# Half of the gate's columns summed on VectorE as rows, with new banks and places for the compressed sums

**Trace summary.** How to read it: one execution, slowest core, us unless ns; L and a number is a source line. 1 busy time by engine, 2 the same in 40 slices (tenths; PEclk the granted TensorE clock), 3 DMA queues, 4 the chain that set the end, 5 groups by cost and what they waited for, 6 DMA issues and landing times.

```text
span 136.8 us, 2094 instructions; the slowest of 8 cores (134.6 to 136.8 us)
## 1 busy us (share of the span) xinstructions
PE 118.7 (87%) x740; PEld 80.0 (58%) x740; DVE 106.5 (78%) x257; ACT 84.0 (61%) x156; POOL 9.6 (7%) x22
## 2 busy tenths in 40 slices
PE   3702379999998699999999999999999999899990
PEld 1101347788775588888885456467655567563450
DVE  3859749888977994799999995485727999993292
ACT  3398655567538838700113599797996799867300
POOL 6500000000000000000000000000029300000000
PEclk9999999999999999999999999999999999999999
DMA  4899999999999999999999720299999999991003
GB/s 40 218 243 313 363 326 341 329 323 357 322 342 308 355 346 334 331 340 336 345 321 335 271 91 0 36 323 273 309 314 318 307 347 293 268 393 53 0 0 79
DMA packets 6699, 36.06 MB, mean 263 GB/s; under 512 B 929, under 2 KB 1313, under 8 KB 3490
## 3 DMA queue, kind: packets, MB, share of 16 engines
q1 hardware_dynamic: 6530, 35.81, 81.0%
q10 hardware_dynamic: 160, 0.13, 0.4%
HBM read 35.68 MB, written 0.26 MB: 263 GB/s over the span
## 4 chain that ended last, share of the span: by engine, by line
DMA 32%; DVE 30%; ACT 15%; PE 8%; issue 7%; SPq 6%; DVEq 0%; ACTq 0%
DMA a_raw<-w_a 16%; DMA kv_raw<-w_kv 15%; DVE lru_h L655 7%; DVE sc_sb L755 3%; DVE sc_sb L745 3%; PE ps L1056 3%; DVE cmp_x L667 2%; ACT lru_d L392 2%; ACT lru_d L397 2%; SPq L240 2%; ACT lru_x L398 2%; ACT kv_hi L375 1%; DVE lru_x L645 1%; SPq L229 1%; PE ps L1020 1%
## 5 line engine op out<-in xcount | busy, mean ns | idle before, releaser
L883 PE MATMUL ps<-h_hl,a_hi 128*128 128x512 f32 x96 | 26.3, 414 | 1.0 <-ACT h_hl L358 1.0
L593 DVE CUSTOM_DVE_ANT_0 ada_w<-ada_w,c_b,cols_sb 128x1024 f32<-128x1024 f32 x16 | 19.9, 1282 | 4.7 <-DMA ada_w<-ada 4.6
L883 PEld LDWEIGHTS ps<-h_hl,a_hi 128*128 128x128 f32 x96 | 18.2, 197 | 5.6 <-ACT h_hl L358 1.4
L866 PE MATMUL ps<-ident,xt 128*128 128x128 f32 x32 | 6.9, 338 | 10.4 <-DVE xt L581 7.1
L345 ACT ACTIVATE a_hi<-a_raw 128x768 fp32r<-128x768 f32 x8 | 6.8, 845 | 13.8 <-DMA a_raw<-w_a 11.6
L866 PEld LDWEIGHTS ps<-ident,xt 128*128 128x128 f32 x32 | 4.5, 168 | 14.7 <-issue 6.8
L905 PE MATMUL ps<-kv_hi,h_hl 128*128 128x512 f32 x32 | 12.6, 393 | 0.0
L906 PE MATMUL ps<-kv_hi,h_hl 128*128 128x512 f32 x32 | 12.5, 389 | 0.0
L883 PE MATMUL ps<-h_hl,a_lo 128*128 128x512 f32 x48 | 12.3, 392 | 0.0
L319 POOL TENSOR_TENSOR lru_c<-lru_c,lru_h 128x512 f32<-128x512 f32 x4 | 5.4, 1378 | 95.9 <-ACT lru_c L434 95.9
L655 DVE SCALAR_TENSOR_TENSOR lru_h<-lru_x,cols_sb,lru_h 128x512 f32<-128x512 f32 x16 | 10.7, 748 | 0.0
(11 more groups left out here) (207 smaller groups left out, 227.6 us busy)
## 6 DMA issues: line engine op xcount, KB each, us to landing
ada_w<-ada SPq DMA_DIRECT2D x7, 1024.0 KB, 16.6
w<-w SPq DMA_DIRECT2D x2, 2048.0 KB, 30.8
gate_w<-gate_w SPq DMA_DIRECT2D x4, 1024.0 KB, 16.8
out_w<-w_o SPq DMA_DIRECT2D x4, 1024.0 KB, 22.7
a_raw<-w_a SPq DMA_DIRECT2D x8, 384.0 KB, 16.8
q_w<-w_q SPq DMA_DIRECT2D x2, 1072.0 KB, 26.0
xt<-x_rows SPq DMA_DIRECT2D x4, 512.0 KB, 7.8
kv_raw<-w_kv SPq DMA_DIRECT2D x2, 1024.0 KB, 20.2
```

The source lines that it names most:

```text
L593: v.tensor_tensor_reduce(out=r[:, part], in0=r[:, part], in1=c_b[:], scale=0.5, scalar=b_col[:, part, k:k + 1], op0=ALU.mult, op1=ALU.add, ...
L866: last = flip(bank(B_T[k % 2])[:, t * P:(t + 1) * P], xt[:, t, k * P:(k + 1) * P], ident[:])
L883: return mm(dst, w[k % A_HL][:, m * P:(m + 1) * P], h[:, k, :], start=start, stop=stop)
```

**Old kernel.**

- median of 3 runs: 138.7 us (138.52 to 138.75)
- profiled execution, its own time: 138.78 us
- its span (slowest core): 136.8 us, the cores 134.6 to 136.8
- granted TensorE clock: 1.0 of full speed, in nearly all of the run
- busy PE / DVE / ACT / POOL: 118.7 / 106.5 / 84.0 / 9.6 us
- DMA read: 35.68 MB
- one sum of a row piece, 128x1024, on VectorE (L593): 1282 ns
- first bias of scores on VectorE (L745): starts at 101.99 us, after 2.54 us without work

**Task.**

```python
mod = jax.nn.silu(c) @ w_ada + b_ada
shift, scale, gate = jnp.split(mod, 3, axis=-1)
h = rms_norm(x, norm_g) * (1.0 + scale[:, None, :]) + shift[:, None, :]
proj = h @ w_in
...
h_lru = rg_lru(causal_depthwise_conv(x_lru, conv_w, conv_b), ...)
y_lru = rms_norm(h_lru, g_out_lru) * jax.nn.silu(z_lru)
...
kc = rms_norm(compress_blocks(k_cmp...), g_k_cmp)
o_nsa = nsa_branches(qh, kc, vc, ks, v_slc, kw, v_win, gate_logits)
y_nsa = rms_norm(o_nsa, g_out_nsa) * jax.nn.silu(z_nsa)
out = jnp.concatenate([y_lru, y_nsa], axis=-1) @ w_out
return x + gate[:, None, :] * out
```

**Change tried.**

- The first 512 gate columns come as rows (two pieces of 1 MB) and are summed over the free axis on VectorE (two reductions a piece); their sums stand in a column, are spread to a diagonal, and a product with ones brings them to all partitions. The other 512 columns stay two products on TensorE.
- The DMA order changes: both row pieces are issued behind the wait for the last keys, ahead of the z weights of the LRU part; the second remaining gate piece waits for the turned keys.
- The sums of the compressed keys' squares and the compressed scores use banks 0 and 1, behind the last bias, instead of 5 and 6 behind z; the LRU part of the output moves to bank 5.
- The compressed keys' low part stands ahead of z on VectorE. The copy of the gate's sums on ScalarE moves behind two other copies; the second one goes.

```diff
-    gate_part = sb("gate_part", [P, D], r_ada + 8192)
+    gate_part = sb("gate_part", [P, 512], r_ada + 8192)
...
-    kn = sb("kn", [P, T, 2 * P], r_a + 16384)
+    kn = sb("kn", [P, T, 2 * P], r_kv + 24576)
...
-    gate_in_w = [sb(f"gate_w{n}", [P, KC, 256], r_kv + 8192 * n) for n in range(4)]
+    gate_r = [sb(f"gate_r{n}", [P, 2, D], r_kv + 8192 * n) for n in range(2)]
+    gate_in_w = [sb(f"gate_w{n}", [P, KC, 256], r_kv + 16384 + 8192 * n) for n in range(2)]
+    gate_diag = sb("gate_diag", [P, 4, P], r_kv)
+    g_col = small("g_col", [P, 4])
...
-    cmp_x = [sb(f"cmp_x{w}", [P, 2, 8, CW * KV], r_t + 4096 * w) for w in range(2)]
+    cmp_x = [sb(f"cmp_x{w}", [P, 2, 8, CW * KV], at) for w, at in enumerate((r_t, r_a + 16384))]
...
-    B_CS = (5, 6)
-    B_SS, B_OUTL, B_OUTN, B_GATE = 5, 1, (0, 3), 7
+    B_CS = (0, 1)
+    B_SS, B_OUTL, B_OUTN, B_GATE = 1, 5, (0, 3), 7
...
+        sp.wait_ge(kv_mm, T)
+        for n in range(2):
+            sp.dma_start(gate_r[n][:].rearrange("p j n -> p (j n)"), gate_rows[n]).then_inc(gate_in[n], 16)
         sp.wait_ge(q_mm, 1)
         for n in range(2):
             sp.dma_start(zl_w[n][:].rearrange("p k n -> p (k n)"), w_z[2 + n]).then_inc(zl_in[n], 16)
-        sp.wait_ge(kv_mm, T)
-        for n in range(4):
-            sp.dma_start(gate_in_w[n][:].rearrange("p k n -> p (k n)"), gate_w[n]).then_inc(gate_in[n], 16)
+        for n in range(2):
+            if n == 1:
+                sp.wait_ge(kt_mm, 2)
+            sp.dma_start(gate_in_w[n][:].rearrange("p k n -> p (k n)"), gate_w[n]).then_inc(gate_in[2 + n], 16)
...
-        act.wait_ge(gp_mm, 2)
-        sc.activation(gate_part[:, 0:512], bank(B_GP), ACT.Copy).then_inc(gp_out, 1)
         act.wait_ge(ck_mm, 1)
...
         pt_copy(4)
         pt_copy(5)
-        sc.activation(root[:, 2:3], eps[:], ACT.Sqrt).then_inc(root_set, 1)
+        act.wait_ge(gp_mm, 2)
+        sc.activation(gate_part[:], bank(B_GP), ACT.Copy).then_inc(gp_out, 1)
+        sc.activation(root[:, 2:3], eps[:], ACT.Sqrt)
...
-        act.wait_ge(gp_mm, 4)
-        sc.activation(gate_part[:, 512:1024], bank(B_GP), ACT.Copy).then_inc(gp_out, 1)
...
         input_gate(3)
+
+        def gate_rows_of(n):
+
+            dve.wait_ge(gate_in[n], 16)
+            for j in range(2):
+                link(v.tensor_tensor_reduce(out=gate_r[n][:, j], in0=gate_r[n][:, j], in1=c_b[:], scale=0.5, scalar=0.0, op0=ALU.mult, op1=ALU.add,
+                                            accum_out=g_col[:, 2 * n + j:2 * n + j + 1]))
+
+        def gate_diagonal(n):
+
+            for j in range(2):
+                v.tensor_scalar(gate_diag[:, 2 * n + j, :], ident[:], g_col[:, 2 * n + j:2 * n + j + 1], None, ALU.mult).then_inc(gate_ready, 1)
+
+        gate_rows_of(0)
+        gate_diagonal(0)
         lru_factor(1)
...
+        gate_rows_of(1)
         add_bias(0)
         add_bias(1)
+        gate_diagonal(1)
         factor(0)
...
         factor(7)
+        dve.wait_ge(kc_hi, 1)
+        dve.wait_ge(vc_ready, 1)
+        v.scalar_tensor_tensor(out=kc_st[:, 1, :], ...).then_inc(kc_ready, 1)
         dve.wait_ge(z_tanh, 1)
...
-        v.scalar_tensor_tensor(out=kc_st[:, 1, :], ...).then_inc(kc_ready, 1)
         lru_scan(1)
...
-            pe.wait_ge(gp_out, 2)
-            for e in range(2):
-                last = mm(ps[e * OWN:(e + 1) * OWN, B_GATE, half * 256:half * 256 + 256], pick[:],
-                          gate_part[:, e * 512 + half * 256:e * 512 + half * 256 + 256], start=True, stop=True)
-            return last
+            pe.wait_ge(gp_out, 1)
+            pe.wait_ge(gate_ready, 4)
+            for j in range(2):
+                mm(ps[0:OWN, B_GATE, half * 256 + j * P:half * 256 + (j + 1) * P], ones[:, 0:OWN], gate_diag[:, 2 * half + j, :], start=True, stop=True)
+            return mm(ps[OWN:P, B_GATE, half * 256:half * 256 + 256], pick[:], gate_part[:, half * 256:half * 256 + 256], start=True, stop=True)
...
         pe.wait_ge(kc_ready, 1)
-        pe.wait_ge(z_ready, 2)
+        pe.wait_ge(biased, 8)
         for kv in range(KV):
...
         turn(7)
-        gate_partial(2)
-        gate_partial(3)
...
         pe.wait_ge(yl_ready, 1)
-        pe.wait_ge(biased, 8)
+        pe.wait_ge(z_ready, 2)
         out_project(B_OUTL, 0, 0, 512).then_inc(lru_mm, 1)
```

More of the change, by code:

```diff
@@ L66, in build_program @@
     c_dram, cols_dram = dram("c_row", [1, D]), dram("cols", [P, COLS])
-    bg_dram = dram("b_gate", [1, D])
-    ada_first, ada, gate_w = dram("ada_first", [2, P, D]), dram("ada", [KC - 1, P, 2048]), dram("gate_w", [4, P, 2048])
+    bg_dram, gate_rows = dram("b_gate", [1, D]), dram("gate_rows", [2, P, 2048])
+    ada_first, ada, gate_w = dram("ada_first", [2, P, D]), dram("ada", [KC - 1, P, 2048]), dram("gate_w", [2, P, 2048])
     w_a, w_kv, w_q = dram("w_a", [KC, P, WA]), dram("w_kv", [2, P, 2048]), dram("w_q", [2, P, 4 * 2 * WQ])
@@ L220, in build_program @@
     (z_mm, z_out, zt_mm, z_tanh, z_ready, gp_mm, gp_out, gate_mm, gate_bc, scores_done, biased, probs, weighed, pt_mm, pt_ready, y_summed, o_sq, o_ss, root_l,
-     root_o, root_set, yn_ready, lru_mm, nsa_mm, base_ready, res_ready, dchain, pchain) = [sem(n) for n in (
+     root_o, gate_ready, yn_ready, lru_mm, nsa_mm, base_ready, res_ready, dchain, pchain) = [sem(n) for n in (
         "z_mm", "z_out", "zt_mm", "z_tanh", "z_ready", "gp_mm", "gp_out", "gate_mm", "gate_bc", "scores_done", "biased", "probs", "weighed", "pt_mm",
-        "pt_ready", "y_summed", "o_sq", "o_ss", "root_l", "root_o", "root_set", "yn_ready", "lru_mm", "nsa_mm", "base_ready", "res_ready", "dchain", "pchain")]
+        "pt_ready", "y_summed", "o_sq", "o_ss", "root_l", "root_o", "gate_ready", "yn_ready", "lru_mm", "nsa_mm", "base_ready", "res_ready", "dchain", "pchain")]
     def sync_program(sp):
@@ L331, in act_program @@
         act.wait_ge(eps_ready, 1)
-        sc.activation(root[:, 4:5], eps[:], ACT.Sqrt).then_inc(root_set, 1)
+        sc.activation(root[:, 4:5], eps[:], ACT.Sqrt)
         for t in range(T):
@@ L370, in act_program @@
             if k == CT:
-                sc.activation(root[:, 5:6], eps[:], ACT.Tanh).then_inc(root_set, 1)
+                sc.activation(root[:, 5:6], eps[:], ACT.Tanh)
         for n in range(2):
@@ L429, in act_program @@
         sc.activation(q_st[:, 0], bank(B_QT)[:, 0:2 * P].rearrange("p (a n) -> p a n", a=2), ACT.Copy).then_inc(q_hi, 1)
-        sc.activation(root[:, 5:6], eps[:], ACT.Sqrt).then_inc(root_set, 1)
+        sc.activation(root[:, 5:6], eps[:], ACT.Sqrt)
         act.wait_ge(one_less_a2, 2)
         sc.activation(lru_c[:], lru_c[:], ACT.Sqrt, scale=0.25).then_inc(sqrt_ready, 1)
-        sc.activation(root[:, 6:7], eps[:], ACT.Exp).then_inc(root_set, 1)
+        sc.activation(root[:, 6:7], eps[:], ACT.Exp)
         def prob(u):
@@ L482, in act_program @@
         pt_copy(7)
-        sc.activation(root[:, 3:4], eps[:], ACT.Exp).then_inc(root_set, 1)
-        act.wait_ge(gp_mm, 4)
-        sc.activation(gate_part[:, 512:1024], bank(B_GP), ACT.Copy).then_inc(gp_out, 1)
+        sc.activation(root[:, 3:4], eps[:], ACT.Exp)
         act.wait_ge(lru_h_ready, CT)
@@ L490, in act_program @@
             sc.activation(c_s[:, a, :], c_s[:, a, :], ACT.Exp, scale=0.25 ** a, bias=c_max[:, a:a + 1], accum_out=c_den[:, a:a + 1]).then_inc(cs_exp, 1)
-        sc.activation(root[:, 7:8], eps[:], ACT.Sqrt).then_inc(root_set, 1)
+        sc.activation(root[:, 7:8], eps[:], ACT.Sqrt)
         act.wait_ge(ct_mm, 1)
@@ L783, in dve_program @@
         factor(7)
+        dve.wait_ge(kc_hi, 1)
+        dve.wait_ge(vc_ready, 1)
+        v.scalar_tensor_tensor(out=kc_st[:, 1, :], in0=bank(B_CB)[:, 256:256 + CW], scalar=gk[:, 2:3], in1=kc_st[:, 0, :].bitcast(F32), op0=ALU.mult,
+                               op1=ALU.subtract).then_inc(kc_ready, 1)
         dve.wait_ge(z_tanh, 1)
@@ L789, in dve_program @@
             v.tensor_tensor(zn, zn, gain[:].unsqueeze(2).broadcast_to([P, CT, OWN]), ALU.mult).then_inc(z_ready, 1)
[L791 to L794, removed]
         lru_scan(1)
@@ L1022, in gate_partial @@
         def gate_partial(n):
-            pe.wait_ge(gate_in[n], 16)
+            pe.wait_ge(gate_in[2 + n], 16)
             if n == 0:
@@ L1027, in gate_partial @@
                 pe.wait_ge(k_ready, 2)
-            if n == 2:
-                pe.wait_ge(gp_out, 1)
             for r in range(2):
                 for g in range(4):
-                    last = mm(ps[32 * g:32 * g + 32, B_GP, n % 2 * 256:n % 2 * 256 + 256], c_rep[:, 4 * r + g, :], gate_in_w[n][:, 4 * r + g, :],
+                    last = mm(ps[32 * g:32 * g + 32, B_GP, n * 256:n * 256 + 256], c_rep[:, 4 * r + g, :], gate_in_w[n][:, 4 * r + g, :],
                               start=(r == 0), stop=(r == 1))
@@ L1202 @@
         "ada": lay(ada_rows[1:]).reshape(KC - 1, P, 2048),
-        "gate_w": lay(w_ada[:, 2 * D:].reshape(P, KC, 4, 256).transpose(2, 0, 1, 3)).reshape(4, P, 2048),
```

(2 more changed lines are left out.)

**Predicted.** TensorE, VectorE and ScalarE handing on score tiles behind one DMA queue, then TensorE's order, set the end; 1.9 to 2.0 us late less 1.45 us back makes about 0.5 us slower: 139.2 us, range 138.1 to 140.2.

**Effect.** The edit cost 1.1% of the run time.

The changed kernel takes 140.17 us (median of 10 runs) against 138.72 us for the kernel before, also 10 runs: 1.47 us more by the ratio of 1.0106, with a 95% interval of 1.0072 to 1.0141. One of the ten after took 152.52 us, with a granted clock of 0.84 on two cores and 0.92 on two more, and is left out of the ratio. The forecast was 139.2 us, slower by 0.5 us, with a range of 138.1 to 140.2 us: the measured time stands at its upper edge. The profiled execution of the changed kernel took 141.26 us, 1.1 us more than the median, so absolute times on its slowest core are partly that core's own lateness.

The account below looks back on a forecast made before the run.

Parts of the forecast that it names:

- the stage at 1.9 to 2.0 us late: At the last score tile: TensorE's turns or VectorE's bias come 1.9 to 2.0 us late, before 1.45 us given back.
- The tail gives back 1.45 us: Compressed scores: two gate products leave TensorE's path, but VectorE's unchanged tail lets the turn come at most about 1.45 us sooner.
- The rows land near 95.3 and 100.1, the z weights near 103.4 and 106.5: DMA queue: reordered and with 2.0 us added, it lands rows at 95.3 and 100.1, z weights at 103.4 and about 106.5.
- The z weights hold TensorE and set the delay: TensorE: second z half waits from 104.65 until 106.5; turns and third scores behind it come about 1.9 us later.
- VectorE is late by the same size through the rows, the first bias at 104.1 instead of 101.99: VectorE: first row sums run 95.3 to about 98, second rows end near 104.1, where first bias starts instead of 101.99.
- The diagonals cost nothing worth a term: VectorE behind the second bias: the prediction's sum gives the second pair of diagonals no time of their own.

**Why the prediction was right in its direction and too small.**

The main cause of the measured 1.47 us more is VectorE's work ahead of the first weighing of a score tile. VectorE got a second pair of row sums ahead of the first bias of scores, and two small products of 128x128 behind the second bias (the diagonals, which spread those sums) that stand in the span of GpSimd's four products and wait for them: 2.43 us in place of 0.48. Measured from each core's first scores, the eighth weighing came 2.0 to 3.1 us later than before (16.22 to 17.29 against 14.18), and the tail behind it gave 1.47 us back (19.00 to 17.53). With the sums left out and the diagonals moved behind GpSimd's products the kernel took 137.31 us, 0.7% less than before; that is what the rest of the change is worth.

The forecast of 0.5 us more was in part luck. It put the stage at 1.9 to 2.0 us late and named two delays of that size, the late z weights and the rows on VectorE. The stage was 2.0 to 2.1 us late on four cores and 2.7 to 3.1 on the other four, but the late z weights showed no part in it, the rows added less than 1.9 us on six of eight cores, and the largest delay that all cores share, the diagonals' wait, was in no term of the sum.

- **The tail gives back 1.45 us: right.** The forecast took the distance from VectorE's finished compressed weights to their turn as the limit, 1.45 us, and not the 1.9 us of gate products that left. The tail shortened by 1.47 us on every core, and the turn now waits for VectorE.
- **The rows land near 95.3 and 100.1, the z weights near 103.4 and 106.5: right.** On the slowest core the rows landed at 96.0 and 99.8 and the z weights at 103.5 and 106.4; the second row sums ran from 101.7 to 104.2.
- **The z weights hold TensorE and set the delay: wrong.** This was the step "would now wait until 106.5, and the turns and third scores behind it come about 1.9 us later". The second z half did start at 106.50 and ran 1.95 us, but the first turn came at 109.37 and waited for VectorE's weighing. With the sums left out, the diagonals moved and the late z weights kept (137.31 us), two cores had their first turn 0.9 us late and yet the same eighth weighing, 14.55 us behind the first scores, as the cores whose z weights were in time.
- **VectorE is late by the same size through the rows, the first bias at 104.1 instead of 101.99: half right, and the number by luck.** The first bias started at 104.24 on the slowest core. Of these 2.25 us, 1.13 us was this core's own lateness, as its first scores were at 102.11 and not at 100.98. From the first scores the bias was 0.4 to 0.5 us later than before on the four cores with early rows, 1.1 us on two (the slowest among them), where the first rows landed late, and 2.2 to 2.3 us on two where the last sum also waited for GpSimd (2.17 and 2.23 us in place of 1.22). Leaving the second sums out took 1.43 us off the changed kernel, to 138.74 us.
- **The diagonals cost nothing worth a term: this is what made the sum too small.** The sum had no term for the second pair of diagonals, although the trace of the kernel before already showed such a wait: with GpSimd at work its second weighing took 1.25 us where the same work takes 0.55. They took 2.43 us in place of 0.48. Two such products alone, added to the kernel before, made it 139.75 us, 0.8% more. Moved behind GpSimd's products, they took 1.04 us off the changed kernel, to 139.13 us.

What the wait is: with GpSimd held back until the diagonals were done, they took 0.48 us in the same place, and the next three VectorE instructions of that form took 1.63, 1.31 and 1.39 us, where they take 0.55, 0.55 and 0.29 alone; the kernel stayed at 139.97 us. An instruction of this form on VectorE waits until GpSimd's current product has ended: on every core of the seven profiled kernels, a diagonal that started with 0.3 us or more of one left ended 0.08 to 0.09 us behind it, and a weighing 0.28 to 0.29 us. The next such instruction meets the next product and pays anew. A weighing that starts in the last 0.25 us of a product pays nothing: the first weighing of the kernel before took 0.55 us with GpSimd at work.

The Trainium skill, "SBUF — State Buffer", section "Who interferes with whom", says that GpSimd and VectorE share one pair of ports as an exclusive lock, which `tensor_scalar` takes in its two-port mode and which instructions with two SBUF inputs contend for when GpSimd reads. The traces agree: the diagonals and weighings (`tensor_scalar`) and one row sum (two SBUF inputs, 2.17 us) waited, while the bias, whose scores come from PSUM, took 0.69 us both with and without GpSimd. In which mode the `tensor_scalar` ran is not shown.

The 1.8 us by which the first bias on the two latest cores differs from the four earliest can be read apart in the traces: 0.8 us is the later start of the first row sum, whose rows landed 6.8 to 6.9 us after issue and not 4.8, and 0.95 to 1.0 us is the last sum's wait for GpSimd. Left open: why the first rows land later on some cores, and what the last 0.37 us of the stage are with the sums left out and the diagonals moved.

**What to carry to other kernels.**

Before a small VectorE instruction is put into "a wait", look which form it has and what GpSimd does in that stretch: here two products worth 0.48 us cost 2.43 us, and a neighbour in the old profile (0.55 us, then 1.25 us for the same work) gave the warning. Count how many instructions of that form fall in GpSimd's span, and what follows them: moving GpSimd behind the two products handed the whole wait to the next three (139.97 us), while moving the two products behind GpSimd took 1.04 us off. And where a product is taken off one engine, the gain ends where the next engine's chain begins, which the idle time in front of the joint step shows.

**What the runs showed of the hardware that was not expected.**

- The wait goes both ways. A source view of GpSimd's products on the slowest core of the changed kernel shows one of them at 2.33 us, where the median is 1.28: it started at 103.00, within a row sum of VectorE that had begun at 102.97 and took its normal 1.22 us.

```profile
L326 POOL TENSOR_TENSOR lru_c<-lru_c,lru_h x4: 1258/1282/2330, 103.0 to 107.8; 128x512 f32<-128x512 f32 x4
```

- The profile puts the wait into the instruction's own duration, not into the idle time before it: the two diagonal products show 2.43 us busy and no releaser. Of the 7.5 us by which VectorE's busy time grew, 1.95 us is such waiting.
- Two VectorE instructions of this form in a row, with GpSimd's products back to back, do not share one wait: two products of 128x128 worth 0.48 us took 1.95 to 2.51 us together, less where the first started later within a GpSimd product, and a weighing of 128x512 behind them another 0.76 us on top of its 0.55.
